# Stick-breaking attention on one core: value products in batches of key tiles, logits piece by piece across query tiles

**Profile.** One profiled execution on the slowest core, in us unless ns is written; L12 is line 12 of the kernel. 1 busy time (PEld: TensorE's weight loads), 2 busy tenths in 40 slices (PEclk: granted clock), 3 DMA queues, 4 the chain that ended last, 5 costly groups with the idle time before them and its releaser, 6 DMA issues. The chain is left out here.

```text
span 4290.0 us, 90861 instructions
## 1 busy us (share of the span) xinstructions
PE 4142.7 (97%) x35784; PEld 3330.7 (78%) x35784; DVE 2381.1 (56%) x3103; ACT 1664.3 (39%) x3296; POOL 816.2 (19%) x657
## 2 busy tenths in 40 slices
PE   7999999997999999999999999999899999999999
PEld 7888899886788888887666666666788888888887
DVE  5344454443444444444888877777566667633222
ACT  4222222223222222222666666666344444421112
POOL 3101111112111111101000000000356666600222
PEclk9999999998999999999999999999999999999999
DMA  2333333334333333335434443443333333365553
GB/s 90 116 120 120 111 110 106 106 100 144 97 106 114 100 107 114 116 117 153 87 82 88 89 92 85 86 85 71 96 98 101 101 101 101 86 204 174 189 184 125
DMA packets 482569, 479.81 MB, mean 112 GB/s; under 512 B 256784, under 2 KB 366992, under 8 KB 476128
## 3 DMA queue, kind: packets, MB, share of 16 engines
q1 hardware_dynamic: 469360, 445.85, 37.3%
q10 hardware_dynamic: 11520, 25.17, 1.6%
q0 software_dynamic: 1392, 4.54, 0.4%
HBM read 305.51 MB, written 169.93 MB: 111 GB/s over the span
## 5 line engine op out<-in xcount | busy, mean ns | idle before, releaser
L1271 DVE TENSOR_TENSOR_SCAN kept<-keep,kept 128x512 f32<-128x512 f32 (+1 forms) x448 | 436.6, 974 | 60.2 <-ACT keep L1233 18.7
L1233 ACT ACTIVATE keep<-z 128x512 f32<-128x512 f32 (+3 forms) x704 | 342.7, 505 | 230.5 <-PE z L1166 218.7
L1176 PE MATMUL turned<-t_identity,kept 128*128 128x128 f32 (+1 forms) x2432 | 376.0, 276 | 22.5 <-DVE kept L1271 22.5
L1243 ACT COPY w<-turned 128x512 f32<-128x512 f32 (+4 forms) x704 | 363.1, 528 | 79.7 <-PE turned L1176 78.2
L1176 PEld LDWEIGHTS turned<-t_identity,kept 128*128 128x128 f32 (+1 forms) x2432 | 277.7, 135 | 134.1 <-ACT w L1243 45.6
L1268 DVE TENSOR_TENSOR_SCAN kept<-keep,hidden 128x512 f32<-128x512 f32 (+3 forms) x256 | 284.2, 1116 | 133.7 <-ACT keep L1233 133.1
L1203 PE MATMUL acc<-w,dv 128*64 128x512 f32 (+3 forms) x1280 | 317.1, 554 | 0.0
L1165 PE MATMUL z<-k_high,q_parts 128*128 128x512 f32 (+3 forms) x704 | 300.0, 427 | 8.5 <-PEq L2210 5.3
L1165 PEld LDWEIGHTS z<-k_high,q_parts 128*128 128x128 f32 x704 | 133.4, 189 | 158.6 <-ACT keep L1233 96.8
L1166 PE MATMUL z<-k_low,q_parts 128*128 128x512 f32 (+3 forms) x704 | 250.6, 360 | 0.0
L1742 POOL TENSOR_TENSOR off<-NT,tri 128x512 f32<-128x512 f32 x165 | 206.0, 1275 | 167.6 <-ACT NT L1646 167.6
(11 more groups left out here) (566 smaller groups left out, 10814.7 us busy)
## 6 DMA issues: line engine op xcount, KB each, us to landing
w_raw0A<-in_w_main SPq DMA_DIRECT2D x42, 512.0 KB, 3.9
w_raw0B<-in_w_main SPq DMA_DIRECT2D x42, 512.0 KB, 4.0
w_raw1A<-in_w_main SPq DMA_DIRECT2D x41, 512.0 KB, 4.0
w_raw1B<-in_w_main SPq DMA_DIRECT2D x41, 512.0 KB, 3.8
KB<-scr_kb SPq DMA_DIRECT2D x33, 512.0 KB, 5.2
AR<-scr_ar SPq DMA_DIRECT2D x33, 512.0 KB, 5.2
y_raw<-scr_y SPq DMA_DIRECT2D x64, 256.0 KB, 4.5
merge<-scr_merge SPq DMA_DIRECT2D x64, 256.0 KB, 5.3
```

What stands on the lines that cost most here:

```text
L1176: mm = pe.transpose(turned[num % TB][0:size, P * r:P * r + P], kept[kept_in(g)][:, src:src + size], t["identity"][:, :])
L1233: act.activation(keep[num % KB][:, 0:size], z[num % ZB][:, 0:size], ACT.Sigmoid, scale=-DH ** -0.5).then_inc(keep_done, 1)
L1243: act.copy(w[num % WB][0:size, c0:512], turned[num % TB][0:size, c0:512]).then_inc(copied, 1)
L1271: dve.tensor_tensor_scan(dst, data, data, kept[kept_in(g)][:, end:end + 1], ALU.mult, ALU.bypass).then_inc(scanned, 1)
```

**Old kernel.**

| what | value |
|---|---|
| median of three executions | 4284.13 us (4281.7 to 4284.21) |
| span of the profiled execution | 4290.0 us |
| TensorE (PE) matmuls busy | 4142.7 us (97%) |
| TensorE weight loads (PEld) busy | 3330.7 us (78%) |
| VectorE (DVE) busy | 2381.1 us (56%) |
| ScalarE (ACT) busy | 1664.3 us (39%) |
| GpSimd (POOL) busy | 816.2 us (19%) |
| granted TensorE clock, mean over the span | 0.989 |
| attention, first matmul to last product with the gate | 2025.9 to 3014.1 us |

**Task.**

```
z           = q . k * 64**-0.5
log_keep    = where(visible, log_sigmoid(-z), 0)
log_between = cumsum(log_keep, over keys, from the right) - log_keep
weights     = where(visible, exp(log_sigmoid(z) + log_between), 0)
o           = weights @ v
y           = o * silu(gate)
```

**Change tried.**

- **Value products.** `flush` and its pairs go. `batches_of` cuts a group's key tiles into batches, the first of nine, the others of eight. After all turns of a batch the value products of the batch *before* it are issued on TensorE in one go, still in pairs inside; a batch of nine ends with one lone product.
- **Logits.** `logits_of` lists the pieces level by level across the four query tiles: all first pieces, then all second ones. The scan of a later piece waits for the scan of its own earlier piece (`earlier`) and no more for the scan just ahead. At most one piece follows each turn; pieces are spread evenly so that a group's pieces are out three turns before its own first turn (`LEAD`), with two turns of look-ahead (`AHEAD_OF`).
- **Sums** stand four turns behind the batch that completes them.
- **Loads.** `due_after`: the odd head's high part of k moves from group 0's `y` to that of group 7 before it, its low part and value steps from group 1 to group 0, its diagonal from 2 to 1. For the first pair all six loads and the steps follow group 0's `y`. The even head's loads stay at groups 3, 4 and 5.
- **Buffers.** `KB` 4 to 6, `WB` 8 to 18; three `w` buffers are cleared instead of two.

```
-LEAD = 2
+BATCH, LEAD, AHEAD_OF = 8, 3, 2
...
+def logits_of(g):
+
+    pieces = {qt: pieces_of(qt) for qt in range(GROUP * rank(g), GROUP * (rank(g) + 1))}
+    deepest = max(len(x) for x in pieces.values())
+    return [(qt, *x[i]) for i in range(deepest) for qt, x in pieces.items() if i < len(x)]
+
+
+def batches_of(g):
+
+    steps = list(range(-1, GROUP * (rank(g) + 1)))
+    return [steps[0:BATCH + 1]] + [steps[at:at + BATCH] for at in range(BATCH + 1, len(steps), BATCH)]
...
+    logits = [(g, *row) for g in range(GROUPS_ALL) for row in logits_of(g)]
+    upto = [sum(len(logits_of(e)) for e in range(g + 1)) for g in range(GROUPS_ALL)]
+    begins = [sum(GROUP * (rank(e) + 1) + 1 for e in range(g)) for g in range(GROUPS_ALL + 1)]
+    due = [(0, upto[0])]
+    for g in range(1, GROUPS_ALL):
+        due.append((max(begins[g] - LEAD, due[-1][0] + 1), upto[g]))
+
+    def wanted(step):
+        for (x0, y0), (x1, y1) in zip(due, due[1:]):
+            if step <= x1:
+                return y0 + (y1 - y0) * max(0, step - x0) / (x1 - x0)
+        return len(logits)
...
+    issue(upto[0], upto[0])
+    held, finished = [], []
     for g in range(GROUPS_ALL):
...
+        for batch in batches_of(g):
+            for kt in batch:
+                issue(upto[g], upto[g])
+                order.append(("turn", g, kt, turned))
+                turned += 1
+                if finished and turned >= finished[0][1]:
+                    order.append(("sum", finished.pop(0)[0]))
+                issue(wanted(turned + AHEAD_OF), 1)
+            held.append((g, [(kt, begins[g] + kt + 1) for kt in batch]))
+            if len(held) > 1:
+                of, steps = held.pop(0)
+                order += [("sum", e) for e, _ in finished]
+                order.append(("values", of, steps))
+                finished = [(of, turned + 4)] if steps[-1][0] == GROUP * (rank(of) + 1) - 1 else []
+            issue(wanted(turned), len(logits))
+    order.append(("values", *held.pop(0)))
+    return order + [("sum", e) for e, _ in finished] + [("sum", GROUPS_ALL - 1)]
...
-KB, WB = 4, 8
+KB, WB = 6, 18
...
             if g == 0:
-                return [(odd, "queries"), (odd, "high")]
-            plan = {0: [(odd, "high")], 1: [(odd, "low"), (odd, "steps")], 2: [(odd, "diagonal")],
+                return [(odd, "queries"), (odd, "high"), (odd, "low"), (odd, "steps")]
+            plan = {0: [(odd, "low"), (odd, "steps")], 1: [(odd, "diagonal")],
                     3: [(even, "queries"), (even, "high")], 4: [(even, "low"), (even, "steps")], 5: [(even, "diagonal")],
-                    7: [(odd + 2, "queries")]}
+                    7: [(odd + 2, "queries"), (odd + 2, "high")]}
...
-            def values(pair):
-                g, kt, num = pair[-1]
-                pe.wait_ge(copied, num + 1)
-                if pair[0][1] < 0:
+            def values(g, steps):
+                pe.wait_ge(copied, steps[-1][1] + 1)
+                if steps[0][0] < 0:
                     value_steps(g)
                     reach(pe, total_done, g - 1)
...
+                for at in range(0, len(steps), 2):
+                    left = [list(products(g, kt, num)) for kt, num in steps[at:at + 2]]
+                    for step in range(2):
+                        for mine in left:
+                            if step < len(mine):
+                                out, lhs, rhs, start, stop, final = mine[step]
+                                mm = pe.matmul(out, lhs, rhs, start=start, stop=stop, skip_group_check=True)
+                                if final:
+                                    mm.then_inc(value_done, 1)
...
                     if not first:
-                        dve.wait_ge(scanned, num)
+                        dve.wait_ge(scanned, earlier + 1)
...
-            pool.memset(w[0][:, :], 0.0).then_inc(cleared, 1)
-            pool.memset(w[5][:, :], 0.0).then_inc(cleared, 1)
+            for b in clear_first:
+                pool.memset(w[b][:, :], 0.0).then_inc(cleared, 1)
```

More of the change, by code:

```diff
@@ L943, in finishing, with kept_in @@
[L943 to L951, removed]
-            if e[3] == last_values[e[1]]:
-                due.append((e[1], steps + lag + 1))
-    return out + [("sum", g) for g, _ in due]
-KB, WB = 4, 8
+def kept_in(g):
+    turn = g % (2 * GROUPS)
+    if rank(g) == 0:
+        return 2 if turn == 0 else 3
+    return (turn - 1) % 2
@@ new lines, in attention_schedule, with issue @@
+def attention_schedule():
+    logits = [(g, *row) for g in range(GROUPS_ALL) for row in logits_of(g)]
[9 more added lines that the diff above has]
+        return len(logits)
+    order, done, turned = [], 0, 0
+    previous = {}
+    def issue(count, most):
+        nonlocal done
+        for _ in range(most):
+            if done >= min(count, len(logits)):
+                return
+            g, qt, k0, size = logits[done]
+            if kept_earlier(g) is not None and turned < begins[kept_earlier(g) + 1]:
+                return
+            order.append(("logits", g, qt, k0, size, done, previous.get((g, qt))))
+            previous[g, qt] = done
+            done += 1
+    issue(upto[0], upto[0])
+    held, finished = [], []
+    for g in range(GROUPS_ALL):
+        for batch in batches_of(g):
[15 more added lines that the diff above has]
+    return order + [("sum", e) for e, _ in finished] + [("sum", GROUPS_ALL - 1)]
@@ L962, in attention_tiles, with uncleared @@
+KB, WB = 6, 18
+def uncleared():
+    written, needed, num = {}, [], 0
+    for g in range(GROUPS_ALL):
+        for kt in range(-1, GROUP * (rank(g) + 1)):
+            b = num % WB
+            if kt < 0 and written.get(b, 512) > 0 and b not in needed:
+                needed.append(b)
+            if kt >= 0:
+                written[b] = min(written.get(b, 512), P * max(0, kt - GROUP * rank(g)))
+            num += 1
+    return needed
 def attention_tiles(nc):
@@ L1045, in head_of @@
             return g // GROUPS
-        def kept_in(g):
-            turn = g % (2 * GROUPS)
-            if rank(g) == 0:
-                return 2 if turn == 0 else 3
-            return (turn - 1) % 2
-        def kept_earlier(g):
-            return next((e for e in range(g - 1, -1, -1) if kept_in(e) == kept_in(g)), None)
         def place(g, qt):
@@ L1156, in value_steps, with logits @@
                     pe.wait_ge(edge_in[head % 2], 16 * loads_of(head))
-            def logits(g, qt, k0, size, num):
+            def logits(g, qt, k0, size, num, earlier):
                 u = head_of(g) % 2
@@ L1219, in _ @@
                     logits(*e[1:])
[L1220 removed]
+                elif e[0] == "turn":
                     turn(*e[1:])
[L1222 to L1224 removed]
+                elif e[0] == "values":
+                    values(*e[1:])
         @block.scalar
         def _(act):
[L1228 removed]
+            for e in order:
                 if e[0] == "logits":
[L1230 removed]
+                    _, g, qt, k0, size, num, earlier = e
                     act.wait_ge(logits_done, num + 1)
```

82 lines of the change are left out of this document (15 added, 67 removed).

**Forecast.** TensorE was taken to bound stages 3 to 6 (numbered by the group being turned), VectorE 7, 0, 1 and 2. A pair of heads at 120.3 against 122.5 meant 14 saved, the clock lost 24: 4294 us, range 4240 to 4345.

**After the run.** The kernel needs nearly the same time, 0.47% more.

| | before | after |
|---|---|---|
| median of four executions | 4282.91 us (4278.35 to 4284.21) | 4303.74 us (4298.81 to 4305.2) |
| ratio to before, 95% interval | | 1.0047 (1.0035 to 1.0059) |
| span of the profiled execution | 4290.0 us | 4303.1 us |
| attention, first transpose to last value product, in it | 979.5 us | 1003.2 us |
| granted TensorE clock, mean over the span | 0.989 | 0.981 |

The change costs 20.8 us, 0.47%; forecast were 10. In the profiled executions the attention is 23.7 longer. What lies around it took 3310.5 and 3299.8.

The account below looks back on a forecast made before the run.

Parts of the forecast that it names:

- TensorE's stages: While groups 3, 4 and 5 are turned, TensorE bounds; forecast lengths 20.3, 20.1 and 15.9 us.
- 11.5 a pair for 36 runs: TensorE, per pair of heads: 36 fewer runs of value products, 0.32 us each beside their columns, save 11.5.
- way in behind logits: TensorE's switch from logits into value products: between 0 and 0.17 us, taken as 0.17, as behind transposes.
- lone products at 1.7: In ranks 2 and 3 a batch of nine ends with a lone product: 1.7 us lost a pair of heads.
- VectorE's stages: While groups 7, 0 and 1 are turned, VectorE bounds; independent scans bring 28.73 us to 27.4.
- The loads: TensorE waits for a new head's low keys: 4.0 us in stage 2, 4.5 in stage 6.
- The clock: TensorE's granted clock falls to 0.50 at each of 15 waits for keys: 1.6 us each, 24 in all.
- Rival (b): TensorE waits for the keys but its clock holds: 4270 us; chance 0.20.
- (c): Slower by the clock alone: a long fall follows each wait for keys, 4 us lost each: 4330; chance 0.13.
- (a): The keys arrive in time, so TensorE has no wait and no fall of its clock: 4199 us; chance 0.13.
- (e): The change doesn't do what it says: each pair inside a batch still pays 0.31 us: about 4370; chance 0.03.
- (d): Pairs of value products inside a batch wait for their weight loads, about 0.2 us each: 4352; chance 0.03.

Follow-up runs that it names:

- kept_warm_fitted: Kernel after, with overwritten 512-column products keeping TensorE busy ahead of the key waits, counts fitted (52 first, 11 odd heads, 20 even): 4276.39 us, ratio 0.9986.
- whole_pairs: loads_from_start with a first batch of ten key tiles instead of nine, so no lone product is left, and 20 w buffers: 4193.98 us, ratio 0.9793.
- pieces_alone: Kernel before with only the pieces level by level and scans waiting for their own earlier piece: 4258.86 us, ratio 0.9948.
- loads_from_start: loads_early, with the first odd head's queries and keys also loaded at the start of the attention: 4209.88 us, ratio 0.9831.
- loads_early: Kernel after with loads of queries and keys one or two groups sooner, first pair left as it was: 4224.42 us, ratio 0.9864.
- tile_order: loads_from_start with the old order of pieces, one query tile's pieces following each other: 4237.54 us, ratio 0.9893.
- kept_warm: Kernel after, with overwritten 512-column products keeping TensorE busy ahead of the key waits (52 first, 19 odd heads, 11 even): 4286.14 us, ratio 1.001.

**Why the prediction was right, and where it was off.**

The sign, the places and the mechanism were those of the forecast; the loss is 21 instead of 10. Most of the difference is in the work and not in the clock: 14 saved and 24 lost to the clock were forecast, and with all falls but one gone *kept_warm_fitted* is 6 below the kernel before in the same runs (4281.95), with 27 for the clock. By pairs of heads, in the recorded executions (from first transpose to first transpose, the last to its last value product):

| | before | after | difference | forecast |
|---|---|---|---|---|
| first pair | 123.8 | 138.6 | +14.8 | -2.2 + 8 + 3.2 = +9.0 |
| six in the middle | 736.6 | 747.9 | +11.3 | 6 x (-2.2 + 3.2) = +6.0 |
| last pair | 119.1 | 116.7 | -2.4 | -2.2 - 4.5 + 1.6 = -5.1 |
| all | 979.5 | 1003.2 | +23.7 | +9.9 |

**TensorE's stages: right.** 3, 4 and 5 were forecast at 20.3, 20.1 and 15.9, with 0.6 for ScalarE, and are 20.88, 20.15 and 15.66. ScalarE's part stands in stage 3 alone (0.45 idle of 20.89). The 11.5 a pair for 36 runs came about by other halves than I thought: 48 runs had a way in of 0.17 and a way out of 0.10, 13.0; of the 12 that are left all but one follow logits and cost 0.18, together 2.2: 10.8 saved. The way in behind logits was bounded by 0 and 0.17; I took 0.17, and it is 0.08. With 12 runs that is 1.1 a pair, with 20 it misled what I expected of the batches of four. The lone products at 1.7 were right (*whole_pairs*).

**VectorE's stages: right in kind, 0.5 short.** 27.4 was forecast for 7, 0 and 1; it is 27.92. Later scans of one level start 1.18 apart instead of 1.30 behind the one ahead, and *pieces_alone* has the three stages at 26.46. With batches they lose 1.5 of that again. The step that was off is that VectorE bounds all three: it does in stage 1 (busy 12.10 of 12.24), but stage 7 grew from 6.13 to 7.93, TensorE is busy for 7.89 of it, and its length is the same whether VectorE is busy for 6.16 of it or for 7.16 (*whole_pairs*).

**The loads: right.** `y` of group 0 was forecast to leave 9.3 into stage 2 and the keys to land 9.1 later, at 18.4; it is 8.90, 8.95 and 17.85. TensorE was to reach the piece at 14.4; it is 15.34 (2332.20 less 2.51, from 2314.35), since stage 2 without the wait is 21.21 and not 20.5 (*loads_from_start*): four tenths of that is idle TensorE, waits for ScalarE that I had put into stages 3 and 4 alone. So the stand is 2.5 to 3.4 and not 4.0. In stage 6 it was forecast at 4.5 and is 4.5 to 5.1; in the first pair at 12.0, and is 12.3. A sum with errors of both signs: stage 2 was to be 24.5 without the clock and is 24.45 (*kept_warm_fitted*), which is luck, a shorter stand behind more work; stage 6 was to be 11.5 and is 12.15.

**The clock: right.** A fall at each of the 15 stands, 24 us forecast; 15 falls and 27 us measured. Rival (b), the stand without the fall, is out: in the kernel before, 1.5 to 1.83 of idle TensorE end stage 1 of every pair, with a fall behind them once; in the kernel after, each of the 15 stands, 2.5 and longer, had one. So is (c): the falls are as long as 6.83 and even 13.65, but much of the long ones lies in the stand itself, as at the second stand above, where 3.79 of 6.82 were busy, and so a fall costs 1.8 and not 4.

**What was mis-sized.** Two terms of the sum. Per pair, stages 7, 0 and 1 (0.5), stage 6 (0.3 unstalled, 0.3 of stand) and the clock (0.2) came out longer, stage 5 shorter (0.2): together 1.1, six times 6.8; before's six hold one fall that the forecast didn't count, 1.5, which leaves the 5.3 between +11.3 and +6.0. And the first and last pairs: the first one's stage 0 is 12.81 against 8.39, 3.1 more than the difference in the other pairs, and no step of the sum looked at it. One piece at most follows each turn there, and VectorE is idle for 3.4 of it, before for 0.9. Part of it is the clock: the fall at the start of the attention lasted 13.65 in this execution and reaches into the stage; in *loads_early* it lasted 10.24, and the same stage took 11.46. Stage 2 of the first pair is 36.2, 2.1 more than the steps give. In the last pair the fall in stage 2 was one of 6.83.

**The other rivals.** (a), keys in time, was priced at 4199 and is *loads_from_start*, 4209.88; the difference is the 1.3 a pair by which stages 7, 0, 1, 2 and 6 came out longer and stage 5 shorter. (e) is out: the nine products of V2 take 4.43 at full clock (*kept_warm_fitted*), or 1.73 ns a column for 2560 columns, way out included. So is (d), by the same row. The rule of the Trainium skill, "TensorE: Matmul & The Clock Gate", Part 3, under what overlaps, that weight loads overlap products in flight only where the row groups differ, would make V2, with four changes of pair, 0.8 longer. The trace disagrees with it here, as it did before: 4.43 is 2560 columns at the 1.69 ns of the prediction and 0.10 for the way out.

**What to carry to other kernels.**

When a change makes the bounding engine faster, ask of each load that is triggered by a *finished result* how much sooner it will be wanted and whether what triggers it came sooner too: here the keys were wanted 15.3 into stage 2 instead of 18.7, and the load that was moved to an earlier result left when it had always left, since that result came a batch later and its sum stood behind seven scans (8.90 into the stage, where the one it replaced left at 9.67). The price was the stand and the fall of the clock behind it. Read the place from the stage, not from the mean: TensorE was busy 97% before and 95% after, and all of the loss that every pair repeats sat in two stages of eight, where one line of the waits view names the buffer. What alternates instructions of two kinds pays for each change, and which kind stands in front decides how much: 0.17 behind transposes, 0.08 behind logits, read from start to start in the timeline.

**What was not expected of the hardware.**

- The way into a run of value products depends on what ran ahead: 0.08 behind a logits product (0.31 against 0.23), 0.17 behind transposes (0.53 against 0.35).
- Behind stands of nearly the same size (4.5 to 5.1) the fall of the clock lasted 3.41 twice, at the two shortest (4.54 and 4.56), and 6.83 five times. Shorter idle times had a fall or none: of seven of 1.80 to 1.83 one had it (before), of seven of 1.92 to 1.94 three (*tile_order*), 2.63 had one and 2.71 none (*kept_warm*). What decides it, no run here shows.
- Products whose results nobody reads, 20 at 0.24 each, kept the clock at full speed through a wait of 5.5 us, and the batch behind the shorter wait went from 6.13 to 4.43.
